# A hybrid decoder block on eight cores: six pieces of work change places in the queues of four engines

## The chip, the cores and the metric

The kernel is one launch of one program on 8 cores of a Trainium2 chip. Each core has TensorE (PE, matrix products), VectorE (DVE), ScalarE (ACT), GpSimd (POOL) and SyncE (SP, which here only starts DMA transfers). Each engine works through its own list of instructions in the order in which the program writes them, and waits at semaphores for the others. The metric is the device time of the slowest core in microseconds (us), lower is better.

## The reference

For a sequence of 2048 tokens of width 1024 the reference computes one layer of a hybrid decoder, all in float32:

```python
h = rms_norm(x, norm1_w)
hq, hf, hi, hg, fq, fk, fv, ff = split(h @ w_in)
f = lb + (1 - lb) * sigmoid(hf)                 # lb: softmax over depth, cumulated, less its first row
S_t = diag(f_t) S_{t-1} + (1 - f_t) i_t^T       # HGRN2, 4 heads of 128, chunkwise
o_a = rms_norm(S_t^T q_t, hgrn_norm_w) * silu(hg)
qh, kh = rms_norm(fq, q_norm_w) / 8, rms_norm(fk, k_norm_w)      # FoX, 8 heads of 64
c = cumsum(log_sigmoid(ff + bias))
o_b = softmax(causal(qh kh^T + c_t - c_s)) @ fv
x = x + concat(o_a, o_b) @ w_out
x = x + relu(rms_norm(x, norm2_w) @ w_up) ** 2 @ w_down
```

## The kernel before

Each core owns two of the 16 tiles of 128 tokens (one early, one late) and computes what these need of the earlier 14 tiles by itself, so the cores exchange nothing. Every large product is made in three passes: an operand is split into a rounded high part and the remainder, its low part, and TensorE adds high times high, high times low and low times high (L116 to L118; on the first use of a weight group L334, L335 and L339). For this, each weight tile is loaded by SP into a raw slot, cut into its high part by ScalarE (`cut_hi`, L251) and into its low part by VectorE (`cut_lo`, L266). A weight group is 1024 rows by 512 columns, in four pairs of row tiles. A raw slot is loaded anew only when the low part of its last user is cut; the ring has five slots, so the load of a pair waits for the low cut of the pair five places before it.

The first pass projects. Its weight groups come in the order HQ and HG (recurrence queries, output gates), FQ (attention queries), HF0 (forget gates of the own tiles), FK (attention keys), FV (attention values with the eight gate columns), then HI and HF for the recurrence. For the two own tiles TensorE goes through HQ, HG, FQ, HF0 and FK pair by pair as the weights come, then `job(FV, 0)` and `job(FV, 1)`; after that it goes through the other 14 tiles, and from there on no weights are missing.

Queries and keys are normed head by head in these steps: ScalarE squares a tile (`square_heads`, L767), VectorE weighs it with the norm's weights (`weigh_heads`, L901) and sums the squares (L904), GpSimd makes the root (`rstd_of_heads`, L730 to L734), VectorE multiplies (`norm_heads`, L910), TensorE turns the tile over (`turn`, L1082), ScalarE and VectorE split the turned tile. In the lists, `turn(0)` stands behind HF0 and `turn(1)` behind the second pair of FK; `turn(TURNS)`, that of the first own keys, between `job(FV, 0)` and `job(FV, 1)`. VectorE's list also has the recurrence queries (`recurrence_query`, L873), the lower bounds (`lower_bounds`, a reciprocal, L954; `lower_bounds_left`, L958 to L962), which the forget gates need later (`forget`), and the output gates (`output_gate`, L879 and L882).

At the end of the first pass the attention gates' logarithms are made: ScalarE's `log_sigmoid`, VectorE's `gate_sums`, TensorE's `gate_products` in the midst of `job(HI, 1)`.

The second pass runs 14 steps `s` of the recurrence beside the attention of 8 heads. In each, ScalarE makes the logarithm of the forget gates and its high part (`high_logs`, L1371), GpSimd the low part (`low_logs`, L1311), and TensorE sums both (`sums`, L1747 and L1748). Around the last step VectorE also cuts the low parts of the output weights OUT0 (L261), the turned mix (`low_mix`, L1562) and the last head's scores (`score`, L1536); the scores and turned tiles share a ring of three PSUM banks, so that the third score product waits for the first to be read, and the fourth for the second. Then come the output projection and the feed-forward layer, in which TensorE is never short of work.

## Time and profile before

| | |
|---|---|
| time, median of 3 runs | 752.57 us (749.32, 752.57, 812.97) |
| the profiled execution's own time | 749.09 us |
| its span on the slowest core (core 1) | 747.3 us |
| spans of the eight cores | 744.1 to 747.3 us |
| TensorE busy on core 1 | 729.5 us, 98% of the span |
| VectorE, ScalarE, GpSimd busy | 60%, 53%, 22% of the span |
| granted TensorE clock | 0.999 to 1.000 of full speed (2.4 GHz) on every core |
| moved by DMA | 120.32 MB, 161 GB/s over the span |

The span runs from a core's first instruction to its last; the time of the execution lies 1.8 us above the longest span. A row of the timeline gives the start of an instruction from the span's start, its duration, its engine and line, what it writes and reads, and in brackets how long the engine stood idle before it and what ended the idle time. TensorE's rows overlap, since a matmul's row reaches to its modelled end while the next has begun. All rows are of core 1 unless a core is named.

### The profile page before, as it was taken

The page shows a single profiled execution, that of the slowest core. Times are in us where ns is not written, and L with a number is a line of the kernel's source. Part 1 is how long each engine was busy: PE and PEld are TensorE (multiplying, and loading weights), DVE is VectorE, ACT ScalarE, POOL GpSimd, SP SyncE. Part 2 cuts the span into 40 slices and gives each one's busy share as a digit, 9 for nine tenths or more (in the row PEclk, how much of TensorE's full clock was granted, in tenths as well). Part 3 has the DMA queues.
Part 4 walks back from the last instruction along what each step waited for, and adds up shares of the span by engine and source line. Part 5 has one row for each costly group of instructions (what it writes and reads, how often), then busy time and mean ns, then how long its engine had stood idle before and what let it go on. Part 6 is the DMA issues. An engine that isn't in the chain of part 4 may idle for free.

```text
span 747.3 us, 11380 instructions; the slowest of 8 cores (744.1 to 747.3 us)
## 1 busy us (share of the span) xinstructions
PE 729.5 (98%) x4397; PEld 638.0 (85%) x4397; DVE 449.3 (60%) x720; ACT 397.2 (53%) x589; POOL 163.7 (22%) x201
## 2 busy tenths in 40 slices
PE   5999899999999999999999999999999999999998
PEld 4777799999989887888888888888889899988996
DVE  4797746766675584564645545466777666564531
ACT  4666544443433265765757575667544656454330
POOL 1012557525253302223131322132400000000000
PEclk9999999999999999999999999999999999999999
DMA  8976575453544396566608051625236577645511
GB/s 220 279 229 200 133 248 171 127 172 125 146 152 127 110 300 192 149 170 182 184 25 216 28 156 55 157 61 162 103 128 212 184 259 234 226 144 195 177 50 56
DMA packets 57829, 120.32 MB, mean 161 GB/s; under 512 B 4016, under 2 KB 32944, under 8 KB 55856
## 3 DMA queue, kind: packets, MB, share of 16 engines
q1 hardware_dynamic: 57776, 119.59, 53.2%
q8 instruction: 35, 0.57, 0.3%
q14 instruction: 18, 0.15, 0.1%
HBM read 104.83 MB, written 14.75 MB: 160 GB/s over the span
## 4 chain that ended last, share of the span: by engine, by line
PE 86%; DMA 5%; DVE 3%; POOL 2%; ACT 1%; issue 1%; SPq 1%; DVEq 0%; ACTq 0%; POOLq 0%
PE banks L116 19%; PE banks L118 19%; PE banks L117 19%; PE banks L1901 4%; PE banks L1900 4%; PE banks L1898 4%; PE banks L1799 3%; PE banks L1813 2%; DMA r_spare<-in_weights 2%; PE banks L535 2%; PE banks L1787 2%; PE banks L1766 2%; PE banks L1790 2%; DVE w_lo L266 1%; PE banks L1820 1%; DMA p_x_tok<-in_x_tok 1%
## 5 line engine op out<-in xcount | busy, mean ns | idle before, releaser
L116 PE MATMUL banks<-w_hi,x_hi 128*128 128x512 f32 (+1 forms) x632 | 225.4, 357 | 1.5 <-DVE w_lo L266 1.5
L118 PE MATMUL banks<-w_hi,x_lo 128*128 128x512 f32 (+1 forms) x632 | 221.3, 350 | 0.0
L117 PE MATMUL banks<-w_lo,x_hi 128*128 128x512 f32 (+1 forms) x632 | 221.1, 350 | 0.0
L116 PEld LDWEIGHTS banks<-w_hi,x_hi 128*128 128x128 f32 x632 | 119.3, 189 | 17.4 <-issue 1.6
L118 PEld LDWEIGHTS banks<-w_hi,x_lo 128*128 128x128 f32 x632 | 119.0, 188 | 17.1
L117 PEld LDWEIGHTS banks<-w_lo,x_hi 128*128 128x128 f32 x632 | 119.3, 189 | 15.3
L261 DVE TENSOR_TENSOR w_lo<-raw,w_hi 128x1024 fp32r<-128x1024 f32 x48 | 56.5, 1220 | 22.4 <-ACT w_hi L246 22.1
L246 ACT CAST w_hi<-raw 128x1024 fp32r<-128x1024 f32 x48 | 47.9, 1047 | 23.4 <-DMA raw<-in_weights 12.4
L313 ACT CAST x_hi<-x_raw 128x1024 fp32r<-128x1024 f32 (+1 forms) x34 | 33.9, 996 | 41.7 <-PE banks L118 36.0
L318 DVE TENSOR_TENSOR x_lo<-x_raw,x_hi 128x1024 fp32r<-128x1024 f32 (+1 forms) x34 | 46.5, 1368 | 8.0 <-ACT x_hi L313 7.9
L251 ACT ACTIVATE w_hi<-raw,w 128x512 fp32r<-128x512 f32 x56 | 36.8, 716 | 16.0 <-DMA raw<-in_weights 13.3
L1901 PE MATMUL banks<-a_ht_hi,w_lo 128*128 128x256 f32 x160 | 45.0, 281 | 0.0
L1900 PE MATMUL banks<-a_ht_lo,w_hi 128*128 128x256 f32 x160 | 45.0, 281 | 0.0
L1898 PE MATMUL banks<-a_ht_hi,w_hi 128*128 128x256 f32 x160 | 44.9, 280 | 0.0
L266 DVE SCALAR_TENSOR_TENSOR w_lo<-raw,w,w_hi 128x512 fp32r<-128x512 f32 x56 | 38.9, 746 | 9.4 <-ACT w_hi L251 9.4
L1306 POOL TENSOR_TENSOR a_kd<-a_key,a_kd 128x512 f32<-128x512 f32 x14 | 18.1, 1294 | 117.0 <-ACT a_kd L1356 117.0
L1543 DVE TENSOR_TENSOR a_pt_lo<-banks,a_pt_hi 128x512 fp32r<-128x512 f32 x48 | 30.8, 681 | 18.5 <-ACT a_pt_hi L1384 18.5
L1520 DVE TENSOR_SCALAR a_v<-banks,rstd 128x512 f32<-128x512 f32 x14 | 10.5, 750 | 50.0 <-PE banks L118 50.0
L1376 ACT ACTIVATE a_p<-a_p,a_low 128x2048 f32<-128x2048 f32 (+1 forms) x16 | 25.3, 1580 | 21.6 <-DVE a_low L1536 21.6
L767 ACT ACTIVATE p_work<-banks,rstd 128x512 f32<-128x512 f32 x18 | 12.4, 688 | 45.8 <-PE banks L118 29.5
L261 DVE TENSOR_TENSOR a_w_lo<-raw,a_w_hi 128x1024 fp32r<-128x1024 f32 x24 | 28.1, 1220 | 13.6 <-ACT a_w_hi L246 13.5
L901 DVE TENSOR_TENSOR p_normed<-banks,small 128x512 f32<-128x512 f32 x18 | 12.4, 689 | 38.9 <-ACT p_work L767 38.9
(248 smaller groups left out, 1614.1 us busy)
## 6 DMA issues: line engine op xcount, KB each, us to landing
raw<-in_weights SPq DMA_DIRECT2D x100, 512.0 KB, 5.6
x_raw<-in_x_t SPq DMA_DIRECT2D x30, 512.0 KB, 4.9
p_x_tok<-in_x_tok SPq DMA_DIRECT2D x16, 512.0 KB, 5.7
keys<-p_turned SPq DMA_DIRECT2D x16, 512.0 KB, 4.1
a_cb<-gate_sums SPq DMA_DIRECT2D x8, 1024.0 KB, 6.7
kst<-keys SPq DMA_DIRECT2D x14, 512.0 KB, 6.4
values<-p_v_stage SPq DMA_DIRECT2D x16, 256.0 KB, 3.3
a_v_raw<-values SPq DMA_DIRECT2D x4, 1024.0 KB, 10.3
```

Of the source, the lines that this page charges most:

```text
L116: nc.tensor.matmul(out, l_hi, r_hi, start=first, stop=False)
L117: nc.tensor.matmul(out, l_hi, r_lo, start=False, stop=False)
L118: return nc.tensor.matmul(out, l_lo, r_hi, start=False, stop=last)
L246: nc.scalar.copy(c.w_hi[SLOT[g]][:, 2 * k:2 * k + 2, 0:BANK], c.raw[slot]).then_inc(c.w_hi_done, 1)
L251: m = nc.scalar.activation(c.w_hi[SLOT[g]][:, d, 0:BANK], c.raw[slot][:, j], ACT.Copy, scale=c.w1[:, d:d + 1])
L261: nc.vector.tensor_tensor(c.w_lo[SLOT[g]][:, 2 * k:2 * k + 2, 0:BANK], raw, c.w_hi[SLOT[g]][:, 2 * k:2 * k + 2, 0:BANK].bitcast(F32), ALU. ...
L266: m = nc.vector.scalar_tensor_tensor(c.w_lo[SLOT[g]][:, d, 0:BANK], raw[:, j], c.w1[:, d:d + 1], c.w_hi[SLOT[g]][:, d, 0:BANK].bitcast(F32 ...
L313: self.nc.scalar.copy(self.hi[:, m % 2, ds], self.raw[:, m % 2, ds]).then_inc(self.hi_done, 1)
L318: self.nc.vector.tensor_tensor(self.lo[:, m % 2, ds], self.raw[:, m % 2, ds], self.hi[:, m % 2, ds].bitcast(F32), ALU.subtract).then_inc(s ...
L1898: nc.tensor.matmul(bank, c.w_hi[SLOT[g]][:, d, hid], ht_hi[:, d, :], start=d == 0 and k % 2 == 0, stop=False, skip_group_check=True)
L1900: nc.tensor.matmul(bank, c.w_hi[SLOT[g]][:, d, hid], ht_lo[:, d, :], start=False, stop=False, skip_group_check=True)
L1901: m = nc.tensor.matmul(bank, c.w_lo[SLOT[g]][:, d, hid], ht_hi[:, d, :], start=False, stop=d == DT - 1, skip_group_check=True)
```

## The change

Nothing is computed in another way; 13 edits put steps into other places of the lists, and one step goes to another engine.

- **Lower bounds.** On VectorE the reciprocal moves from ahead of the cuts of HF0 to between its second and third pair, and the three operations of `lower_bounds_left` to behind the second cut of FK.
- **First queries.** The weighing and the sum of squares, one function before, become two (`weigh_heads`, `sum_squares`). For the first query tile both move ahead of the output gates. For the second own key tile the weighing moves ahead of the norm of the first, and its sum stays behind that. The wait count in `output_gate` follows this order.
- **First own keys' turn.** On TensorE `turn(TURNS)` moves behind the first half of `job(FV, 1)`.
- **Gates' logarithms.** `log_sigmoid` moves ahead of ScalarE's first cut of HF, `gate_sums` ahead of VectorE's first cut of HF and of `inputs(0)`.
- **Last low logarithms.** Those of the last step (`s = EARLIER - 1`) go from GpSimd to VectorE (`last_low_logs`), between the cuts of the second and third pair of OUT0; the third cut moves behind `low_mix(0)`.

```diff
--- before.py
+++ after.py
@@ -853,8 +853,8 @@
         cut_hi(nc, act, c, HI, (2, 3))
         copy_turn(TURNS + TT - 1)
         tiles.cut_hi(act, c, TT + 1)
+        log_sigmoid()
         cut_hi(nc, act, c, HF, (0,))
-        log_sigmoid()
         cut_hi(nc, act, c, HF, (1,))
         tiles.cut_hi(act, c, SECOND)
         cut_hi(nc, act, c, HF, (2, 3))
@@ -874,10 +874,11 @@
                                     ALU.mult).then_inc(c.acc_free, 1)
 
         def output_gate(n):
+
             src = bank(HG, n)
             dve.wait_ge(sig_done, n + 1)
             nc.vector.scalar_tensor_tensor(c.g_own[:, n], src, c.rstd[:, n:n + 1], sig[:, n], ALU.mult, ALU.mult).then_inc(c.acc_free, 1)
-            dve.wait_ge(c.acc_free, JOB[(HG, n)] + 1)
+            dve.wait_ge(c.acc_free, JOB[(HG, n)] + 1 + 1)
             by_head = c.g_own[:, n].rearrange("p (h e) -> p h e", h=HH)
             nc.vector.tensor_tensor(by_head, by_head, c.hgrn_w[:].unsqueeze(1).broadcast_to([P, HH, P]), ALU.mult).then_inc(g_step, 1)
 
@@ -900,6 +901,10 @@
                 dve.wait_ge(turn_ready, i - 1)
             nc.vector.tensor_tensor(heads(normed[:, i % 2]), heads(src), c.qk_w[:, w:w + 1, :].broadcast_to([P, FH, FD]),
                                     ALU.mult).then_inc(c.acc_free, 1)
+
+        def sum_squares(g, n):
+            i = norm_index(g, n)
+            dve.wait_ge(squared, i + 1)
             dve.wait_ge(head_rstd, 3 * i)
             nc.vector.tensor_reduce(qss[:], heads(work[:]), AX.X, ALU.add).then_inc(head_sums, 1)
 
@@ -989,16 +994,19 @@
         dve.wait_ge(c.dve_made, 9)
         recurrence_query(0)
         recurrence_query(1)
+        cut_lo(nc, dve, c, HF0, (0, 1))
         lower_bounds()
-        lower_bounds_left()
-        cut_lo(nc, dve, c, HF0)
+        cut_lo(nc, dve, c, HF0, (2, 3))
+        weigh_heads(FQ, 0)
+        sum_squares(FQ, 0)
         output_gate(0)
         output_gate(1)
-        weigh_heads(FQ, 0)
         cut_lo(nc, dve, c, FK, (0,))
         norm_heads(FQ, 0)
         weigh_heads(FQ, 1)
+        sum_squares(FQ, 1)
         cut_lo(nc, dve, c, FK, (1,))
+        lower_bounds_left()
         norm_heads(FQ, 1)
         cut_lo(nc, dve, c, FK, (2, 3))
         low_turn(0)
@@ -1008,9 +1016,11 @@
         forget(0)
         cut_lo(nc, dve, c, FV, (2,))
         weigh_heads(FK, 0)
+        sum_squares(FK, 0)
         cut_lo(nc, dve, c, FV, (3,))
+        weigh_heads(FK, 1)
         norm_heads(FK, 0)
-        weigh_heads(FK, 1)
+        sum_squares(FK, 1)
         forget(1)
         low_turn(1)
         tiles.cut_lo(dve, OWN)
@@ -1027,6 +1037,7 @@
             if n + 1 < TT:
                 tiles.cut_lo(dve, n + 1)
             weigh_heads(FK, n)
+            sum_squares(FK, n)
             if part in (0, 1):
                 within.dve_queries(dve, h, (within.FIRST, within.SECOND)[part])
             done = (h, 0) if part == 2 else ((n - OWN) // 3 - 1, 1) if n >= OWN + 3 and (n - OWN) % 3 == 0 else None
@@ -1047,9 +1058,9 @@
         value(TT - 1)
         gate_biased()
         tiles.cut_lo(dve, TT + 1)
+        gate_sums()
         cut_lo(nc, dve, c, HF, (0,))
         inputs(0)
-        gate_sums()
         cut_lo(nc, dve, c, HF, (1,))
         tiles.cut_lo(dve, SECOND)
         gate_padded()
@@ -1104,8 +1115,8 @@
                 turn(1)
         pe.wait_ge(ff_ready, 1)
         job(FV, 0)
+        job(FV, 1, range(DT // 2))
         turn(TURNS)
-        job(FV, 1, range(DT // 2))
         pe.wait_ge(f_step, 2)
         within.turn_tokens(pe, OWN)
         job(FV, 1, range(DT // 2, DT))
@@ -1306,7 +1317,7 @@
                 nc.gpsimd.tensor_tensor(kd[:], key[:, s % 2], kd[:], ALU.mult).then_inc(kd_done, 1)
 
         def low_logs(s):
-            if s < EARLIER:
+            if s < EARLIER - 1:
                 pool.wait_ge(lnf_hi_done, s + 1)
                 nc.gpsimd.tensor_tensor(lnf_lo[:, s % 2], lnf[:], lnf_hi[:, s % 2].bitcast(F32), ALU.subtract).then_inc(lnf_lo_done, 1)
 
@@ -1561,6 +1572,12 @@
             src = ring("mix", 0, j)[:, 0:len(MIXES[j]) * P].rearrange("p (n t) -> p n t", t=P)
             nc.vector.tensor_tensor(mix_block(mt_lo, j), src, mix_block(mt_hi, j).bitcast(F32), ALU.subtract).then_inc(mt_lo_done, 1)
 
+        def last_low_logs():
+
+            s = EARLIER - 1
+            dve.wait_ge(lnf_hi_done, s + 1)
+            nc.vector.tensor_tensor(lnf_lo[:, s % 2], lnf[:], lnf_hi[:, s % 2].bitcast(F32), ALU.subtract).then_inc(lnf_lo_done, 1)
+
         def carry_total(s):
 
             if 1 <= s < EARLIER:
@@ -1667,11 +1684,13 @@
                 inputs(s)
                 carry_total(s)
                 if s == EARLIER - 1:
-                    cut_lo(nc, dve, c, OUT0, (1, 2))
+                    cut_lo(nc, dve, c, OUT0, (1,))
+                    last_low_logs()
                 else:
                     low_probs(h, 4, 5)
         h = FH - 1
         low_mix(0)
+        cut_lo(nc, dve, c, OUT0, (2,))
         score(h, 0, 1, 2)
         low_mix(1)
         score(h, 3, 4, 5)
```

VectorE's list from the recurrence queries to the first norm, before (`w_lo1` with `small` and `one_less`: HF0 and the lower bounds; `g_own`: output gates; `p_normed` and `p_qss`: weighing and sum; `w_lo0`: FK; `r_spare` is the fifth raw slot):

```order
L873 TENSOR_SCALAR r_q_tok_66<-banks,rstd 128x512 x2
L954 RECIPROCAL small<-one_less 128x512
L958 TENSOR_TENSOR one_less<-one_less,small 128x512
L960 TENSOR_TENSOR small<-one_less 128x512
L962 TENSOR_SCALAR one_less<-small 128x512
L266 SCALAR_TENSOR_TENSOR w_lo1<-raw,w1,w_hi1 128x512 x4
L266 SCALAR_TENSOR_TENSOR w_lo1<-r_spare_68,w1,w_hi1 128x512 x2
L266 SCALAR_TENSOR_TENSOR w_lo1<-raw,w1,w_hi1 128x512 x2
L879 SCALAR_TENSOR_TENSOR g_own<-banks,rstd,p_sig_83 128x512
L882 TENSOR_TENSOR g_own<-g_own,small 128x512
```

and the same stretch now, to the norm of the first queries:

```order
L873 TENSOR_SCALAR r_q_tok_66<-banks,rstd 128x512 x2
L266 SCALAR_TENSOR_TENSOR w_lo1<-raw,w1,w_hi1 128x512 x4
L959 RECIPROCAL small<-one_less 128x512
L266 SCALAR_TENSOR_TENSOR w_lo1<-r_spare_68,w1,w_hi1 128x512 x2
L266 SCALAR_TENSOR_TENSOR w_lo1<-raw,w1,w_hi1 128x512 x2
L902 TENSOR_TENSOR p_normed_85<-banks,small 128x512
L909 TENSOR_REDUCE p_qss_87<-p_work_84 128x8
L880 SCALAR_TENSOR_TENSOR g_own<-banks,rstd,p_sig_83 128x512
L883 TENSOR_TENSOR g_own<-g_own,small 128x512
```

The first two low pairs of HF0 stand ahead of the reciprocal, and the first sum of squares ahead of the output gates, whose two other operations follow and then the first cut of FK and the norm.

VectorE's list at the last step of the recurrence, before (`a_lnf`: the carried sum; `w_lo1`: OUT0; `a_mt_lo`: turned mix; `a_p`: the last head's first score):

```order
L1520 TENSOR_SCALAR a_v_3705<-banks,rstd 128x512
L1574 TENSOR_TENSOR a_lnf_3703<-banks,a_first_3723 1x512
L261 TENSOR_TENSOR w_lo1<-raw,w_hi1 128x2x512 x2
L1562 TENSOR_TENSOR a_mt_lo_3727<-banks,a_mt_hi_3726 128x384
L1536 ISA a_p_3715,a_low_3716<-banks,a_cb_3711 128x512
```

and now:

```order
L1531 TENSOR_SCALAR a_v_3723<-banks,rstd 128x512
L1591 TENSOR_TENSOR a_lnf_3721<-banks,a_first_3741 1x512
L261 TENSOR_TENSOR w_lo1<-raw,w_hi1 128x2x512
L1579 TENSOR_TENSOR a_lnf_lo_3725<-a_lnf_3721,a_lnf_hi_3724 128x512
L1573 TENSOR_TENSOR a_mt_lo_3745<-banks,a_mt_hi_3744 128x384
L261 TENSOR_TENSOR w_lo1<-raw,w_hi1 128x2x512
L1547 ISA a_p_3733,a_low_3734<-banks,a_cb_3729 128x512
```

One instruction (`a_lnf_lo`) has come in ahead of the scores and left GpSimd's list; the two cuts of OUT0 stand apart.

## Rows read from the trace of the kernel before

**Rows 1.** The page, part 1: busy time, share of the span, instructions, core 1.

```profile
PE 729.5 (98%) x4397; PEld 638.0 (85%) x4397; DVE 449.3 (60%) x720; ACT 397.2 (53%) x589; POOL 163.7 (22%) x201
```

**Rows 2.** Cores: span and mean granted clock.

```profile
core 1: 747.3 us, clock 0.999
core 4: 746.3 us, clock 1.000
```

**Rows 3.** Timeline, TensorE, first pass: start, duration, instruction, idle before and its end.

```profile
45.62 0.39 PE L334 MATMUL banks<-w_hi,x_hi 128*128 128x512 f32 x1
45.85 0.40 PE L335 MATMUL banks<-w_hi,x_lo 128*128 128x512 f32 x1
46.77 0.73 PE L339 MATMUL banks<-w_lo,x_hi 128*128 128x512 f32 x2 [0.52 <-DVE w_lo L266]
...
58.62 0.66 PE L1082 MATMUL banks<-ident,p_normed 128*128 128x128 f32 x4 [0.95 <-DVE p_normed L910]
...
76.74 0.35 PE L116 MATMUL banks<-w_hi,x_hi 128*128 128x256 f32 x1 [1.46 <-DVE w_lo L266]
...
79.21 0.66 PE L1082 MATMUL banks<-ident,p_normed 128*128 128x128 f32 x4 [0.80 <-DVE p_normed L910]
```

**Rows 4.** Waits of TensorE on core 4: total, times, longest.

```profile
PE banks L1082 <- DVE p_normed L910: 0.8, 1, 0.8
PE banks L116 <- DVE w_lo L266: 0.6, 1, 0.6
PE banks L1088 <- DVE p_sums_ex L944: 0.4, 1, 0.4
```

**Rows 5.** Timeline, VectorE, first pass.

```profile
40.01 3.34 DVE L954 RECIPROCAL small<-one_less 128x512 f32<-128x512 f32 x1
...
45.30 2.74 DVE L266 SCALAR_TENSOR_TENSOR w_lo<-raw,w,w_hi 128x512 fp32r<-128x512 f32 x4
...
52.77 0.69 DVE L882 TENSOR_TENSOR g_own<-g_own,small 128x512 f32<-128x512 f32 x1
...
53.98 0.68 DVE L904 TENSOR_REDUCE p_qss<-p_work 128x8 f32<-128x512 f32 x1
...
57.87 0.69 DVE L910 TENSOR_TENSOR p_normed<-p_normed,p_qrs 128x512 f32<-128x512 f32 x1 [1.89 <-POOL p_qrs L734]
...
63.58 1.41 DVE L266 SCALAR_TENSOR_TENSOR w_lo<-raw,w,w_hi 128x512 fp32r<-128x512 f32 x2
...
75.19 1.40 DVE L266 SCALAR_TENSOR_TENSOR w_lo<-raw,w,w_hi 128x512 fp32r<-128x512 f32 x2
```

**Rows 6.** Timeline, ScalarE, first pass.

```profile
39.76 2.63 ACT L251 ACTIVATE w_hi<-raw,w 128x512 fp32r<-128x512 f32 x4 [0.84 <-DMA raw<-in_weights]
...
71.39 1.34 ACT L251 ACTIVATE w_hi<-raw,w 128x512 fp32r<-128x512 f32 x2 [4.37 <-DMA raw<-in_weights]
```

**Rows 7.** Chain that ended last: start, duration, the fourth value pair's load.

```profile
65.01 6.36 DMA raw<-in_weights
```

**Rows 8.** Weight loads issued from 24 to 80 us, core 1; the fourth value pair, core 0.

```profile
DMA to landing us min/median/max: 3.5/7.5/11.5
DMA to landing us min/median/max: 3.6/3.6/3.6
```

**Rows 9.** Stretch 65 to 72 us: engines' busy times, clock, DMA share, GB/s.

```profile
65.00:72.00 7.00, 7.00 (x38) 5.91 (x37) 6.96 (x12) 1.98 (x4) 0.00 (x0) 1.00 0.68 156
```

**Rows 10.** Timeline, TensorE, last step of the recurrence.

```profile
523.52 0.50 PE L1747 MATMUL banks<-a_lnf_hi,carry_r 128*128 128x512 f32 x1 [1.09 <-POOL a_lnf_lo L1311]
...
525.11 0.40 PE L1787 MATMUL banks<-kst,q 128*128 128x512 f32 x1
```

**Rows 11.** Timeline, GpSimd, last step: the low logarithms.

```profile
520.88 2.59 POOL L1311 TENSOR_TENSOR a_lnf_lo<-a_lnf,a_lnf_hi 128x512 fp32r<-128x512 f32 x1 [0.84 <-ACT a_lnf_hi L1371]
```

**Rows 12.** Timeline, VectorE, last step.

```profile
520.00 2.34 DVE L261 TENSOR_TENSOR w_lo<-raw,w_hi 128x1024 fp32r<-128x1024 f32 x2
...
522.73 0.67 DVE L1536 CUSTOM_DVE_ANT_0 a_p<-banks,a_cb 128x512 f32<-128x512 f32 x1
```

## Prediction, made before the changed kernel was run

> **What bounds the kernel now.** I read the page's busy times first, then the spans by core, then TensorE's timeline wherever it stood idle, and only then the other engines around those places. TensorE is busy for 729.5 of 747.3 us [rows 1, 2], so the reader should look for what is left: some 18 us, most of it ahead of the first product and behind the last, which is not touched. What an edit can win is one of the few waits between. In the first pass on core 1 there are four [rows 3]: at 46.77 for a low part of HF0, at 58.62 for the normed first queries, at 76.74 for the fourth low pair of the values, at 79.21 for the normed first own keys. Between there and the end of the gates core 1 has none; core 4 has one of 0.4 us at the gates' products and no wait at the first two places [rows 4]. In the second pass one counts, at 523.52, for the last low logarithms [rows 10].
>
> An idle time is less than the delay. Two products in a row start 0.23 us apart, but each row lasts 0.39, so the trace calls TensorE busy for 0.16 us after the next could have begun [rows 3]. At 46.77 the delay is 46.77 - 45.85 - 0.23 = 0.69 us, against 0.52 idle. I add 0.16 to each of the others: 1.11, 1.62 and 0.96 in the first pass, 1.25 in the second, 5.6 us together on core 1.
>
> **The change, part by part.**
>
> *Lower bounds.* Before, the reciprocal starts at 40.01 and lasts 3.34 us, and with the three operations behind it holds the first cut of HF0 until 45.30 [rows 5]. Now the cuts come first; ScalarE starts on their high parts at 39.76 and needs 2.63 for two pairs [rows 6], so the first low pair is done at about 42.5 and the second at 43.8. TensorE asks at 46.1. The 0.69 is gone. Reciprocal and the other two pairs follow to 43.8 + 3.3 + 2.7 = 49.8. The three operations left over (about 1.9 us, 45.30 less the reciprocal's end) come back behind FK's second cut; there they lie beside GpSimd's root of the second queries.
>
> *First queries.* Weighing and sum take 1.2 us, so the sum ends at 51.1 instead of 54.66 [rows 5]. From the sum's end to the norm GpSimd needs 3.2 us (54.66 to 57.87), which gives 54.3. VectorE meanwhile makes the four gate operations and the first FK cut, 2.8 and 1.4 us, so it comes to the norm at 55.2 and ends at 55.9. TensorE asks at 58.62 - 1.11 - 0.69 = 56.8. The 1.11 is gone, with 0.9 us to spare; if that cover went, each microsecond of lateness would come back in full. Behind it the list is 55.9, weighing and sum 57.1, second FK cut 58.4, the lower bounds' rest 60.3 (GpSimd answers at the same time), norm 61.0. The third FK cut thus starts at about 60.9 instead of 63.58 [rows 5], 2.7 us earlier. The output gates end at 53.9, half a microsecond later than before (52.77 + 0.69); FK's first products next need what they release, behind the turn asked for at 56.8, so that costs nothing.
>
> *What is late next.* SP's queue loads the fourth value pair when the third FK pair is cut, at 65.01 now [rows 7], so at 62.3 then. It took 6.36 us to land; taking the same, it lands at 68.7. From the landing to the end of TensorE's wait the trace shows 76.74 - 71.37 = 5.37 us, through ScalarE's cut, which waited 4.37 us for it [rows 6], the square, VectorE's weighing and sum, and the cut at 75.19 [rows 5]; the order of that chain is unchanged. So the pair is there at 74.0. TensorE asks at 76.74 - 1.62 - 0.69 - 1.11 = 73.3. Of 1.62 there remains 0.7; I take 0.9 won, in bounds of 1.62 won (a landing in 3.6 us, as on core 0 [rows 8]) and a loss (a landing like the slowest row's 11.5, below).
>
> *First own keys' turn.* It moves behind half a value job. Twelve products of that job take 79.21 - 0.96 - 76.74 = 1.51 us, the half has 24, so 3.0. The turn is asked for at 74.0 + 1.5 + 3.0 = 78.5. The sum behind which GpSimd starts ends at 72.4, the norm is made at 72.4 + 3.2 + 0.7 = 76.3. The 0.96 is gone. The half job now needs the banks of both own key tiles, so the second weighing was moved ahead of the first norm: it ends 0.7 us behind the low pair of 74.0, and TensorE needs 1.5 from there.
>
> *Gates' logarithms.* On core 1 nothing waits for them; on core 4 TensorE does for 0.4 us idle [rows 4], 0.56 with the overlap. One VectorE cut and one product lie ahead of the sums no longer, over 2 us, so I take all of it as won there. The high cut of HF that comes later has the rest of `job(HI, 1)` as cover.
>
> *Last low logarithms.* GpSimd needs 2.59 us from 520.88 [rows 11]. VectorE's subtraction of two 128x512 tiles in SBUF lasts 0.69 (the norm of rows 5). It stands behind one cut of OUT0, half of 2.34 from 520.00 [rows 12], and the high part is there at 520.8, so it ends at 521.9; TensorE asks at 523.52 - 1.25 = 522.3. The 1.25 goes, but the scores behind come later: the first starts at 522.73 + 0.65 = 523.4 and is read at 524.1, while the third score product, freed of the wait, asks at 525.11 - 1.25 = 523.9 [rows 10], and the fourth, which waits for the second score (0.75 more), about 0.25 after that again. I take 0.55 given back and 0.7 won, in bounds of 0 and 1.25, nearer the middle as both ends come from the same rows.
>
> **Sum.** Core 1: 0.69 + 1.11 + 0.9 + 0.96 + 0.7 = 4.4, so 742.9. Core 4 has only the later waits: 0.8 + 0.6 + 0.4 idle [rows 4], with 0.16 each 2.3, and 0.7: 3.0 from 746.3 [rows 2], so 743.3, which becomes the slowest. The span shrinks by 4.0 us. The profiled execution took 749.09 us with its span of 747.3, so **745.1 us**. That execution lies 0.2 below the lowest and 3.5 below the median of the runs shown; such a scatter belongs into the upper side of the range.
>
> **Rivals.**
>
> *Loads are the bound.* If the queue hands out a fixed rate, issuing 2.7 us earlier changes nothing, the pair lands at 71.4 and TensorE's wait ends at 76.74 as before. Then the first two gains only lengthen the third wait, and core 1 keeps 0.96 + 0.7 = 1.7: 747.4 us. For it: the same load took 6.36 us on core 1 and 3.6 on core 0 at the same time [rows 7, 8]. Against: in that stretch the DMA engines are busy 0.68 of the time at 156 GB/s, with two loads under way [rows 9]. The Trainium skill (HBM Reference, Specifications) has the two cores of a pair share one stack, some 358 GB/s for each; by that rule earlier loads of one core only meet its neighbour's, and the time would be this rival's. The trace does not bear it out, as 156 GB/s is under half of that share. 17%.
>
> *VectorE becomes the bound at the last step.* If the scores lose all that the logarithms win, core 4 gains 2.3 and core 1 3.7: slowest 744.0, 745.8 us. For it: VectorE is only 0.4 us away from the first score after the cuts [rows 12]; against it: TensorE has other products between the third score and the sums. 20%.
>
> *Slower than before.* The loads FK2 to FV0 now go out sooner and closer together, and the fourth value pair could land as slowly as the slowest load of that part, 11.5 us [rows 8]: at 73.8, with TensorE going on at 79.2. Its wait is then 5.9 instead of 1.62, a loss of 4.2 against 3.5 won elsewhere: 749.9 us. It decides from a landing 10.7 us behind the issue. Against it: the 11.5 belongs to the start, when many loads were queued; here two are. 4%.
>
> **How the numbers follow.** Forecast 57%, the rivals 17, 20 and 4, 2 for what I have not seen. The best case (all of 1.25, no wait left at the values) makes core 4 gain 3.5: 744.6. The range is 743.0 to 750.5: below it a run luckier than the profiled one, above it the rivals to 749.9 and the forecast with the scatter of 3.5 us. All cases lie within 1% of the time before, and a measurement of this kernel tells about 2% from no change, so: faster by over 2% 0.01, within 2% 0.97, slower 0.02.
>
> **What would show it.** Right: no TensorE idle row ahead of HF0's first low product, ahead of the first turn and ahead of the turn of the own keys; at most 0.7 us ahead of the fourth value pair on core 1; no wait for `a_lnf_lo`, but short ones of TensorE for the last head's third and fourth score. The first sum of squares ends near 51, the third FK cut starts near 61, the load of the fourth value pair goes out near 62.3. Core 4's gates' products follow without idle time. Wrong: a value wait ending at 76.7 again (the loads), waits of over 1.2 us at the last scores, or a span that shrinks by less than 2 us although these waits are gone, which would mean that a later DMA returns them.

## The result, and the profile after

The changed kernel takes 745.97 us (median of seven runs, 745.34 to 805.07), the kernel before in the same company 749.81 (a company is a set of kernels run in turn on one chip). The ratio of the runs compared is 0.9948, with a 95% interval of 0.9934 to 0.9963: faster by half a per cent, which is within the 2% that the forecast counts as no change. The few runs that lie 10 us and more above the rest, here and below, show a lower granted clock on one die and are left out of every comparison.

The profiled execution took 746.13 us, with a span of 744.4. Page part 1, for core 4, the slowest (it answers to [rows 1]), and spans with granted clock ([rows 2]):

```profile
PE 729.1 (98%) x4397; PEld 639.1 (86%) x4397; DVE 450.3 (60%) x721; ACT 397.4 (53%) x589; POOL 162.3 (22%) x200
```

```profile
core 1: 740.5 us, clock 0.999
...
core 4: 744.4 us, clock 1.000
core 5: 744.3 us, clock 0.999
core 6: 741.7 us, clock 1.000
core 7: 743.6 us, clock 1.000
```

One instruction has gone from GpSimd to VectorE. Core 1, the slowest before, is now the fastest; core 4 gained only 1.9 us.

TensorE on core 1 at the three places of [rows 3] (start, duration, instruction; an idle time would stand in brackets), and on core 0 at the fourth value pair:

```profile
45.54 0.63 PE L339 MATMUL banks<-w_lo,x_hi 128*128 128x512 f32 x2
56.21 0.60 PE L1093 MATMUL banks<-ident,p_normed 128*128 128x128 f32 x4
76.97 0.60 PE L1093 MATMUL banks<-ident,p_normed 128*128 128x128 f32 x4
```

```profile
74.67 0.36 PE L116 MATMUL banks<-w_hi,x_hi 128*128 128x256 f32 x1 [1.19 <-DVE w_lo L266]
```

HF0's low part, the first turn and the own keys' turn carry no bracket any more. The value pair's wait is gone on core 1 and has appeared on core 0, which had none.

VectorE on core 1 ([rows 5]): first cuts of HF0, reciprocal, first sum, first norm, third cut of FK, fourth cut of the values.

```profile
40.59 2.74 DVE L266 SCALAR_TENSOR_TENSOR w_lo<-raw,w,w_hi 128x512 fp32r<-128x512 f32 x4 [0.72 <-ACT w_hi L251]
43.24 3.35 DVE L959 RECIPROCAL small<-one_less 128x512 f32<-128x512 f32 x1
...
49.66 0.68 DVE L909 TENSOR_REDUCE p_qss<-p_work 128x8 f32<-128x512 f32 x1
...
54.36 0.69 DVE L915 TENSOR_TENSOR p_normed<-p_normed,p_qrs 128x512 f32<-128x512 f32 x1
...
60.69 1.41 DVE L266 SCALAR_TENSOR_TENSOR w_lo<-raw,w,w_hi 128x512 fp32r<-128x512 f32 x2
...
70.57 1.40 DVE L266 SCALAR_TENSOR_TENSOR w_lo<-raw,w,w_hi 128x512 fp32r<-128x512 f32 x2
```

The last step of the recurrence on core 1: VectorE's low logarithms, and TensorE at the third and fourth score, with the product ahead of each ([rows 10 to 12]).

```profile
515.24 0.67 DVE L1579 TENSOR_TENSOR a_lnf_lo<-a_lnf,a_lnf_hi 128x512 fp32r<-128x512 f32 x1
```

```profile
517.65 0.39 PE L118 MATMUL banks<-w_hi,a_mt_lo 128*128 128x512 f32 x1
518.18 0.50 PE L1806 MATMUL banks<-kst,q 128*128 128x512 f32 x1
518.52 0.40 PE L1809 MATMUL banks<-kst,q 128*128 128x512 f32 x1
518.98 0.50 PE L1806 MATMUL banks<-kst,q 128*128 128x512 f32 x1
```

Starts 0.23 us apart would be the pitch; 0.53 and 0.46 leave delays of 0.30 and 0.23 us where about 1.3 stood ahead of the carry product.

What is larger than in the profile of the kernel before lies elsewhere. Waits of TensorE on core 4, and on core 7 with ScalarE's behind them (total, times, longest):

```profile
PE banks L1806 <- DMA kst<-keys: 1.9, 1, 1.9
```

```profile
PE banks L116 <- DVE p_normed L902: 1.3, 1, 1.3
PE banks L1806 <- DMA kst<-keys: 0.9, 1, 0.9
...
ACT p_x_tok L761 <- DMA p_x_tok<-in_x_tok: 11.1, 1, 11.1
```

Two late loads: the last columns of the first head's keys hold the first score near 289 us, and the third token tile (`p_x_tok`), for which ScalarE waits 11.1 us up to 101.4, holds a product near 106.8.

**A table by stretch.** TensorE runs the same 4397 entries in every kernel here, so the time between the starts of two of them can be set against the shortest that any core of any kernel showed. What a core has above that is its loss in the stretch. Mean over the eight cores of one profiled run, in us; the stretches between those listed lose 0.00 to 0.15:

```
stretch (entries of TensorE)     before   changed  changed, once more
to the first turn (0-200)          1.91      0.54      0.69
values, own keys (200-420)         1.87      0.19      0.19
third token tile (420-640)         0.02      0.40      0.50
gates (1560-1600)                  0.15      0.00      0.00
first score (1600-1700)            0.28      0.90      0.54
last low logarithms (2980-3050)    0.95      0.02      0.02
sum of these                       5.18      2.05      1.94
```

The four edited places win 4.1 us, and two places that the change does not touch lose 1.0 more than in the profile of the kernel before (0.38 and 0.62; 0.74 in the second profile). The stretch of the first score has two tight places: the keys near 289 us, and a tile of x near 275.

How much of that 1.0 the change brings in is less sure than it looks. A kernel below that has the first pass of the kernel before ("logarithms alone") loses 0.46 and 0.14 at the same two places, so against that profile the changed kernel loses 0.7 and 0.4 more there. The late loads belong to the kernel before as well, and come and go from one execution to the next.

### The profile page after: what moved, and what is told of

Same layout as the page of the kernel before. It is cut to its first block, busy times and chain, and to the rows that moved or that the text cites. A ratio compares the mean times of both kernels' runs of the same rounds, so it can differ in the third digit from the quotient of the medians.

```text
span 744.4 us, 11397 instructions; the slowest of 8 cores (740.5 to 744.4 us)
## 1 busy us (share of the span) xinstructions
PE 729.1 (98%) x4397; PEld 639.1 (86%) x4397; DVE 450.3 (60%) x721; ACT 397.4 (53%) x589; POOL 162.3 (22%) x200
## 4 chain that ended last, share of the span: by engine, by line
PE 96%; DMA 2%; DVE 1%; ACT 0%; SPq 0%; issue 0%; DVEq 0%
PE banks L116 21%; PE banks L118 21%; PE banks L117 21%; PE banks L1920 4%; PE banks L1919 4%; PE banks L1917 4%; PE banks L1818 3%; PE banks L1832 2%; PE banks L334 2%; PE banks L535 2%; PE banks L339 2%; PE banks L335 2%; PE banks L1806 2%; PE banks L1809 2%; PE banks L1785 2%; PE banks L1839 2%
## 5 line engine op out<-in xcount | busy, mean ns | idle before, releaser
L246 ACT CAST a_w_hi<-raw 128x1024 fp32r<-128x1024 f32 x24 | 24.4, 1048 | 23.4 <-DMA raw<-in_weights 18.2
```

The source lines that it names most:

```text
L246: nc.scalar.copy(c.w_hi[SLOT[g]][:, 2 * k:2 * k + 2, 0:BANK], c.raw[slot]).then_inc(c.w_hi_done, 1)
```

## Experiments

My theory: the time is the sum of TensorE's waits, each edit takes its own away, and late loads on one core of each pair give part back. Rivals: the loads alone set the front; the scores take back the logarithms; the late loads are one loss that moves, not several.

One time is the slowest of eight cores and scatters by 1 us, so beside the median of the runs compared (six of the changed kernel's seven) and the ratio stands the mean of all eight spans over those runs, with its standard error, and the mean span of the earlier and the later core of each pair (0 and 1, 2 and 3, and so on).

```
kernel                       time    ratio  95% interval      mean of spans  earlier  later
before (4 companies)        749.5 to 750.1                    745.6 to 746.0 (earlier 744.1 to 744.5, later 747.1 to 747.5)
changed                     745.75  0.9948  0.9934 to 0.9963  742.5 +-0.1      741.5  743.6
changed, once more          747.55  0.9965  0.9954 to 0.9977  743.0 +-0.2      741.8  744.3
logarithms back             748.38  0.9971  0.9953 to 0.9990  743.8 +-0.1      742.4  745.1
logarithms alone            748.97  0.9992  0.9981 to 1.0002  744.8 +-0.1      743.2  746.3
lower bounds back           746.77  0.9965  0.9949 to 0.9982  743.1 +-0.2      741.8  744.4
first weighing back         748.20  0.9974  0.9959 to 0.9990  743.7 +-0.2      742.0  745.4
own keys' turn back         747.37  0.9969  0.9957 to 0.9981  743.4 +-0.1      742.1  744.6
gates' logarithms back      746.75  0.9964  0.9947 to 0.9982  742.9 +-0.3      741.6  744.2
last keys early             745.94  0.9944  0.9928 to 0.9961  742.5 +-0.1      741.7  743.4
HI later                    745.88  0.9953  0.9935 to 0.9970  742.8 +-0.2      741.7  743.8
three load edits            747.13  0.9966  0.9952 to 0.9980  743.1 +-0.2      742.0  744.1
two load edits              744.89  0.9934  0.9917 to 0.9951  741.9 +-0.2      741.3  742.5
two load edits, again       744.11  0.9925  0.9910 to 0.9940  741.5 +-0.2      740.8  742.1
```

The changed kernel itself differs by 1.8 us in time and 0.5 in the mean of the spans from one company to the other, so an edit's effect below some 0.5 us is not resolved by these columns unless both kernels ran in one company.

The table by stretch, one profiled run of each (first turn, values, third tile, first score, logarithms):

```
logarithms back         0.78  0.29  0.51  0.97  0.94
logarithms alone        1.58  1.81  0.46  0.14  0.02
lower bounds back       1.36  0.21  0.32  0.38  0.03
first weighing back     1.60  0.88  0.01  0.46  0.02
own keys' turn back     0.76  1.53  0.50  0.77  0.02
gates' logarithms back  0.59  0.31  0.59  0.35  0.03
last keys early         0.87  0.04  1.07  0.00  0.02
HI later                0.94  0.13  0.01  1.78  0.01
three load edits        0.91  0.17  0.01  2.04  0.02
two load edits          0.67  0.25  0.01  0.13  0.02
two load edits, again   0.75  0.21  0.01  0.02  0.02
```

### The changed kernel once more

> The changed kernel as it is, beside the two others of this call, for a second profile of it. Both theories: no wait at 46, 58, 79 and ahead of the gates' products, and the stage with the last low logarithms 11.3 us on every core. My theory of the rest: one core of each pair ends 2 to 3 us behind its neighbour, and the waits at 74, 106, 275 and 289 stand on the later core, not on the same cores as in the first profile; 746.0 us. Rival (the waits belong to fixed cores, by their distance or their data): they stand on cores 4, 5, 7 and 2 again.

Measured: the waits at 46, 58 and 79 us and ahead of the gates' products are gone on all eight cores. Cores 0, 3, 5 and 7 are the later ones here, and every wait of the late loads stands on one of them; in the first profile the later ones were 0, 2, 4 (5 just behind it, with the same wait) and 7. So it is mostly one core of a pair, and not always the same; fixed cores are ruled out.

### Last low logarithms: back, and alone

```diff
-            if s < EARLIER - 1:
+            if s < EARLIER:
-                    cut_lo(nc, dve, c, OUT0, (1,))
-                    last_low_logs()
+                    cut_lo(nc, dve, c, OUT0, (1, 2))
-        cut_lo(nc, dve, c, OUT0, (2,))
```

> The changed kernel with the last low logarithms back on GpSimd and the cuts of OUT0 in one piece. My theory: on every core TensorE waits 1.1 us again (1.25 in start to start) ahead of the last carry product near 520 us, the two short waits that stand there now (0.30 ahead of the third score, 0.22 ahead of the fourth) shrink to the 0.2 of before, and GpSimd's subtraction lasts 2.6 instead of nothing; net 0.7 to 1.0 us later, 746.8 against 746.0. Rival (the scores take back all): the last product comes at the same time, 746.0, and the third and fourth score then show that they need what the wait gave.

> The kernel before with the low logarithms' edit alone (VectorE makes the last ones between the two cuts of OUT0). My theory: the stage with them takes 11.3 instead of 12.25 us on every core, 0.92 us, and nothing else changes, so the mean of the eight spans and the time fall by 0.9: 748.7 against 749.6. Rival (the first scores behind give it back): the next stage grows from 9.24 us or the one after it by as much, and the time stays at 749.6.

GpSimd and TensorE on core 1 of the kernel with the logarithms back:

```profile
517.20 2.59 POOL L1322 TENSOR_TENSOR a_lnf_lo<-a_lnf,a_lnf_hi 128x512 fp32r<-128x512 f32 x1 [0.83 <-ACT a_lnf_hi L1382]
```

```profile
519.84 0.51 PE L1764 MATMUL banks<-a_lnf_hi,carry_r 128*128 128x512 f32 x1 [1.08 <-POOL a_lnf_lo L1322]
```

The wait is back at its old size on every core, and the stretch loses 0.94; the mean of the spans rises by 0.8 to 1.3. Alone, the edit takes the same stretch from 12.25 to 11.32 us on every core and the mean of the spans down by 0.8 (745.6 to 744.8). Its time gains only 0.08%, in an interval that reaches no change: a slowest core says little of a part this small. The rival, that the scores take back all, is out.

The same run shows the late load at the third token tile in a kernel whose first pass has none of the edits. Two cores have it; on core 4 ScalarE waits up to 9.7 us for `p_x_tok`, VectorE behind it, and TensorE stands idle:

```profile
PE banks L116 <- DVE p_normed L901: 1.3, 1, 1.3
```

### First weighing back

```diff
-        weigh_heads(FQ, 0)
-        sum_squares(FQ, 0)
         output_gate(0)
         output_gate(1)
+        weigh_heads(FQ, 0)
+        sum_squares(FQ, 0)
```

> The changed kernel with weighing and sum of the first queries back behind the four gate operations. My theory: the first sum ends near 53.9 instead of 51, the norm near 57.0 instead of 56, TensorE waits 0.1 to 0.5 us again ahead of the first turn on the later core of each pair, and the loads of the last FK and of the value pairs go out 0.5 to 1.5 us later, which makes no wait at the fourth value pair where it lands in 3.6 us and one of 1 to 2 us where it needs 6. Time +0.2 to +0.5, 746.3. Rival (the loads are the bound): the fourth value pair lands at the same time as in the changed kernel although it is asked for later, so the wait there is the same, 1.4 us on one core or none, and the first turn's is the only change.

Missed in size. TensorE on core 7 at the first turn, with VectorE's first cut of HF0 on that core:

```profile
59.46 0.66 PE L1093 MATMUL banks<-ident,p_normed 128*128 128x128 f32 x4 [2.41 <-DVE p_normed L915]
```

```profile
42.98 2.74 DVE L266 SCALAR_TENSOR_TENSOR w_lo<-raw,w,w_hi 128x512 fp32r<-128x512 f32 x4 [2.54 <-ACT w_hi L251]
```

HF0 came 2.4 us later here than on core 1 above (42.98 against 40.59; 43.69 on core 1 of this run), and then most of the 2.8 us of the output gates' operations shows at the turn: 2.58 us on core 7, 2.31 on core 1, none on the other six. On core 5 the fourth value pair, asked for at 63.9 and landed in 6.5 us, cost 2.40. The mean of the spans rises by 0.7 to 1.2. The edit pays on the core whose loads are late, and there more than a profile of luckier loads showed.

### Lower bounds back

```diff
-        cut_lo(nc, dve, c, HF0, (0, 1))
         lower_bounds()
-        cut_lo(nc, dve, c, HF0, (2, 3))
+        lower_bounds_left()
+        cut_lo(nc, dve, c, HF0)
```

> The changed kernel with all four operations of the lower bounds back ahead of the cuts of HF0. My theory: the cuts of HF0 end 1.0 us later, TensorE waits 0.45 to 0.7 us again near 46 on the cores whose HF0 lands late (two or three of eight), the first norm comes 1 us later and TensorE waits up to 0.5 near 58 on these; nothing else changes, since the three operations no longer stand behind the second cut of FK and the third cut comes as early as now. The slowest core +0.3 to +0.8: 746.5. Rival (that place is covered by the loads): no wait at 46, time as the changed kernel, 746.0.

Waits of TensorE on its core 7:

```profile
PE banks L339 <- DVE w_lo L266: 1.6, 1, 1.6
```

Six of eight cores delay at HF0's low part, by 0.28 to 1.75 us, more of them than expected; none delays at the first turn. The stretch to the first turn loses 1.36, against 0.54 and 0.69. The time, 746.77, lies between the changed kernel's two (745.75 and 747.55), and the mean of the spans 0.1 to 0.6 above its two, so the cost of 0.3 to 0.8 that I expected is seen at its place but not resolved in the time.

### Own keys' turn back

```diff
-        job(FV, 1, range(DT // 2))
         turn(TURNS)
+        job(FV, 1, range(DT // 2))
```

(and the second weighing behind the first norm again)

> The changed kernel with the turn of the first own keys back ahead of the half value job, and the second weighing behind the first norm. My theory: TensorE waits 0.9 us (0.8 idle) ahead of that turn on every core, from the products after the first turns to the next token's the stage grows from 34.3 to 35.2, and the time by 0.9: 746.9. Rival (the wait only shifts what a late load would cost): on cores where a later load makes TensorE wait near 106 or 289 that wait shrinks by as much, and the time stays within 0.3 of 746.0.

On seven cores TensorE delays there, by 0.62 to 0.96; on core 4 not. The stretch is 0.9 to 1.5 longer on the five of them without a late value pair, and the mean of the spans rises by 0.3 to 0.8. The rival's trade with later waits is not seen: third tile and first score lose 1.27 together, the changed kernel 1.30 and 1.04.

### Gates' logarithms back

```diff
-        log_sigmoid()
         cut_hi(nc, act, c, HF, (0,))
+        log_sigmoid()
...
-        gate_sums()
         cut_lo(nc, dve, c, HF, (0,))
         inputs(0)
+        gate_sums()
```

> The changed kernel with the gates' logarithms and sums back behind the first high and low cut of HF. My theory: TensorE waits 0.5 to 0.6 us ahead of the gates' products near 275 on the cores that are late in their pair (two of eight before) and nothing elsewhere; the gates' sums are stored up to 2 us later, so the last columns of the keys are asked for later too, and the first score's wait near 289 grows by 0.5 to 1.5 on the later cores; time +0.5 to +1.0: 746.7. Rival (the x tile of the second pass is what is late there): the wait at 275 is the one of the changed kernel, 0.6 to 0.8, and the time stays.

TensorE on core 6, the only core with the wait:

```profile
272.94 0.49 PE L1099 MATMUL banks<-p_gate,later 128*128 128x128 f32 x2 [0.40 <-DVE p_sums_ex L949]
```

Within 0.3 of the changed kernel by the mean, so the cost is not resolved; the expected growth of the first score's wait is not seen. How large the term can be, the kernel with the logarithms alone shows, whose gates have the old order. Its core 4, the slowest at 748.2, had HF's load late: ScalarE's cut waited 4.61 us for it, the logarithms stood behind that cut, and TensorE waited for them:

```profile
PE banks L1088 <- DVE p_sums_ex L944: 2.2, 1, 2.2
```

### Last keys early, and HI later: one late load cured

```diff
         tiles.load(sp, SECOND + 1)
+        c.wait_turns(sp)
+        head_keys.load(sp, 0, slice(S - 2 * P, S))
         sp.wait_ge(gl_act, 4)
```

> The changed kernel with one edit on SP's list: the last 256 columns of the first head's keys are loaded ahead of the wait for the gates' sums, not behind their store. My theory (late loads on one core of each pair give back part of what the change wins): issued at 273 instead of 281 they land by 282, the waits of the first score product near 289 (2.06 us on core 4, 1.39 on core 5, 1.08 on core 7, 0.48 on core 2) are gone and the slowest core ends 1.0 to 1.8 us earlier: 744.6. Rival (the DMA is full in 260 to 280, so one early load makes another late): the x tile, the last low parts or the gates' sums land later by as much and a wait of 0.5 to 2 us appears between 273 and 292; time 745.5 to 746.5. Second rival: the gates' sums themselves land at 289 and VectorE's first score waits for them; TensorE then stands behind VectorE at the fourth score and keeps the time.

```diff
-        load_group(sp, c, inp["weights"], HI)
         for n in range(OWN, LAST):
...
             store_v(n)
+            if n == OWN + 1:
+                load_group(sp, c, inp["weights"], HI)
```

> The changed kernel with one edit on SP's list: the four loads of the HI weights (2 MB, wanted near 250 us) go out one stage of the token loop later, behind the second token tile's loads. My theory: ScalarE's wait for the third token tile's values (11 us up to 112 on core 7) falls under 4 us, and TensorE's waits near 106 us (1.51 on core 7, 0.79 on core 5, 0.34 on core 2) are gone; core 7 and core 5 end 0.8 to 1.5 us earlier, the slowest core (4, which has none there) the same: 745.5 to 746. Rival (these waits come from VectorE or ScalarE order, not from the loads): the waits at 106 stay within 0.3 us of what they are.

Each edit does what it says. With the keys early, the stretch of the first score takes 21.45 us on all eight cores; with HI later, that of the third tile takes 33.23 on all eight. The stretch 90 to 101 us on core 7 of the changed kernel, and then with HI later (length; busy times and counts of PE, weight loads, VectorE, ScalarE, GpSimd; clock, DMA share, GB/s):

```profile
90.00:101.00 11.00, 11.00 (x71) 9.85 (x71) 5.55 (x14) 0.32 (x1) 3.30 (x5) 1.00 1.01 316
```

```profile
90.00:101.00 11.00, 11.00 (x72) 9.85 (x71) 6.68 (x15) 6.07 (x17) 7.28 (x12) 1.00 0.54 133
```

But neither clearly lowers the mean of the spans (742.5 and 742.8, the changed kernel's 742.5 and 743.0). In the profiles the untouched place has grown: with the keys early, TensorE's wait at the third tile reaches 2.4 us on core 3; with HI later, the wait for the keys 2.0 on core 7:

```profile
PE banks L116 <- DVE p_normed L904: 2.4, 1, 2.4
```

```profile
PE banks L1807 <- DMA kst<-keys: 2.0, 1, 2.0
```

Third tile and first score together lose 1.07 and 1.79, against 1.30 and 1.04 in the two profiles of the changed kernel. My theory, in which each late load costs its own wait, forecast 744.6 with the keys early, and 745.94 was measured; with HI later it let the slowest core stay, and 745.88 says nothing. The theory is not shown, but not refuted either: what one cure is worth is no more than the changed kernel's two companies differ by, and the profile with HI later is that of the slowest of its eight runs (748.71 us), so its 1.78 need not be typical. The places that the rivals named fell: with the keys early no wait stands between 273 and 292, with HI later none near 106.

### Three load edits

```diff
-        head_keys.load(sp, 0, slice(0, S - 2 * P))
-        head_keys.load_queries(sp, 0)
         load_group(sp, c, inp["weights"], HF, (0, 1))
...
         load_group(sp, c, inp["weights"], HF, (2, 3))
+        head_keys.load(sp, 0, slice(0, S - 2 * P))
+        head_keys.load_queries(sp, 0)
```

(with their two waits, on top of the two edits above)

> The changed kernel with three edits on SP's list: the last columns of the first head's keys ahead of the gates' sums, HI's four loads one stage later, and the first head's other keys and queries behind all loads of HF, so that HF and the x tile have the queue first. Theory A (each late load costs its own wait): no wait over 0.3 us near 106, 275 and 289 on any core; the stage with the third token tile takes 33.2 us and the one with the first score 21.45 on all eight cores; what is left is the fourth value pair (up to 1.4 on a core); slowest core 742.5 to 743.0, time 744.5. Theory B (the two cores of a pair meet at the first tight load, one of them loses 2 us and is then out of step, so the loss is the same wherever the tight load stands): the waits at these three places are gone, but one core of each pair loses 1.5 to 2.5 us at another load, the fourth value pair near 74 or those near 57, and the time stays at 745.7 to 746.2.

A failure of its own making. Waits on core 2:

```profile
DVE a_p L1548 <- DMA a_cb<-gate_sums: 6.3, 1, 6.3
...
PE banks L1807 <- DVE a_low L1548: 2.2, 1, 2.2
```

The gates' sums now stand behind the moved loads and the last keys, VectorE's first score waits 6.3 us for them, and TensorE runs out of banks. The first score loses 2.04; nothing about A or B follows.

### Two load edits, the sums' store not held up

```diff
         sp.wait_ge(gl_act, 4)
         sp.dma_start(cum_out, cb_t[:]).then_inc(c.cum_stored, 16)
...
+        c.wait_turns(sp)
+        head_keys.load(sp, 0, slice(S - 2 * P, S))
         sp.wait_ge(c.cum_stored, 16)
```

(with HI's loads one stage later)

> The changed kernel with two edits on SP's list: HI's four loads one stage later, and the last columns of the first head's keys during the flight of the gates' sums' store, ahead of its end (the other keys stay ahead of HF, the sums' store is not held up). Theory A (each late load costs its own wait): the stage with the third token tile takes 33.2 us on all eight cores and the one with the first score 21.45 to 22; mean of the eight spans 0.8 us below the changed kernel, slowest core 742.5 to 743, time 744.5 to 745. Theory B (the cores of a pair meet at the first tight load and the loser stays 2 us behind wherever that is): these waits are gone or small, but one core of each pair loses as much at the fourth value pair near 74 or the x tile near 275; mean of the spans as the changed kernel within 0.3, time 745.7 to 746.3.

> The kernel with both load edits once more, for more runs of it. Theory A (both places had to be cured together): again 33.2 us for the stage with the third token tile and 21.45 to 22.5 for the one with the first score, the spans of a pair within 1.5 us of each other, 744.9 us, 0.993 of the kernel before. Rival (the three runs that the last comparison rests on were lucky): 746 to 747.5, as the changed kernel in the same company, with one core of each pair 2 to 3 us behind.

SP's queue on core 4 of the changed kernel, and of the second run of this one:

```profile
277.12 0.32 SPq L693 DMA_DIRECT2D gate_sums<-p_cb_t  x1
280.54 0.32 SPq L1261 DMA_DIRECT2D a_cb<-gate_sums  x1
280.95 1.41 SPq L570 DMA_DIRECT2D kst<-keys  x2
```

```profile
278.39 0.32 SPq L694 DMA_DIRECT2D gate_sums<-p_cb_t  x1
278.81 1.10 SPq L570 DMA_DIRECT2D kst<-keys  x2
280.71 0.33 SPq L1262 DMA_DIRECT2D a_cb<-gate_sums  x1
```

The keys go out 0.4 instead of 3.8 us behind the sums' store. Both waits are gone on every core; the two stretches lose 0.14 and 0.03 together, the 0.14 from 0.96 us on core 5 at the tile of x near 275. The first comparison rests on three runs, 2.7 us under the changed kernel in the same company (744.89 against 747.55). The second, on five, gives 744.11 and 0.9925, with an interval that touches the one of the changed kernel's first company and lies clear of the second's. This version beats both kernels. The later core of a pair is 1.2 to 1.3 us behind instead of 2.1 to 2.5. What theory A expects comes out for the two together: the two stretches lose 0.9 to 1.3 less than in the changed kernel, and the mean of the spans falls by 1.1 in the same company (743.0 to 741.9). For one alone it is not shown.

## Why the prediction came out as it did

**Place by place** the change wins what the steps say, or more.

- *Lower bounds, first queries.* On core 1 the sum ends at 50.3 (forecast 51.1), the norm starts at 54.4 (55.2), the third FK cut at 60.7 (60.9), and TensorE turns without a wait at 56.2. To the first turn core 1 won 49.70 - 47.37 = 2.33 us, against 1.80 forecast.
- *Fourth value pair.* The load is the second of the first row below (core 1), then the row of core 0; ScalarE's cuts behind show when they landed.

```profile
57.59 4.86 SPq L235 DMA_DIRECT2D raw<-in_weights  x2
...
65.72 1.34 ACT L251 ACTIVATE w_hi<-raw,w 128x512 fp32r<-128x512 f32 x2 [2.11 <-DMA raw<-in_weights]
```

```profile
63.31 0.33 SPq L235 DMA_DIRECT2D raw<-in_weights  x1
...
69.32 1.34 ACT L251 ACTIVATE w_hi<-raw,w 128x512 fp32r<-128x512 f32 x2 [4.49 <-DMA raw<-in_weights]
```

  On core 1 it went out at 62.1 (forecast 62.3), but landed at 65.7, not 68.7: it took 3.6 us instead of the 6.36 that I carried over, and the cut came at 70.57 instead of 72.6. So the 0.7 that should have stayed on core 1 stayed nowhere there; core 0 got 1.35, issued at 63.3 and landed 6 us later. The mean over the cores answers the rival of the loads: the stretch lost 1.87 before and 0.19 now.
- *Own keys' turn.* Gone on every core, and back on seven of eight when the edit is undone.
- *Gates.* 9.50 to 8.93 on core 4: 0.57 against 0.56.
- *Last logarithms.* 0.93 won instead of 0.7. The term mis-sized was what the scores give back: 0.30 + 0.23, less the 0.21 that stood at the fourth score before, so some 0.3 to 0.4 and not 0.55. The rival that VectorE becomes the bound at the last step is out.

**The step that failed** is the sum by core: "core 4 has only the later waits", 3.0 won, slowest at 743.3. Core 4 won its terms (2.1 at the values, 0.57 at the gates, 0.93 at the logarithms) and lost 2.62 more in the stretch of the first score than before, where it had lost 0.25 (2.06 now at the keys, 0.64 at the tile of x); its span fell by 1.9 only because TensorE's first product came 0.9 earlier. Core 1 won 6.8 instead of 4.4: of the 2.4 more, 0.5 came up to the first turn, 1.1 at the values and own keys, 0.2 at the logarithms and 0.7 at the first score, which no edit touches. I read one profile as if each core had its own waits. Which core of a pair is behind changes from run to run, and it is mostly that one that waits at the tight loads. Of 4.1 us won at the edited places 0.4 to 1.0, by the profile taken for before, went to two loads, wanted at 106 and 289 us. The text named that sign ("a later DMA returns them") for a shrinkage under 2 us; it was there at a shrinkage of 2.9.

The forecast of 745.1 lies 0.9 under the median of 745.97, as the mean of the slowest spans does: 744.25 over six runs, against 743.3. That it came so close is in part luck. It started from a profile whose slowest span, 747.3, is 0.7 to 1.5 below the mean of the kernel before in its companies (748.0 to 748.8). And the 4.0 us forecast as won agree with the medians of the first company (749.76 to 745.75), but not with those of the second (749.81 to 747.55, 2.3 us).

**Left open.** That a pair out of step meets less at the later loads, so that a cure of one place only moves the collision to the next, fits some of the tables, but was not shown: the traces of two cores are not set against one clock here. A run with one core of a pair held back was not tried.

## What to carry to other kernels

Take the terms of a sum from all cores of a profile and not from the slowest alone, and set the time between the same two entries of the bound engine's list against the shortest that any core shows: where no load is late the loss by stretch repeats to some 0.02 us, while a time scatters by 1. Where a load is late it scatters too, so take more than one profile of either kernel before calling a wait new. When an edit off the loads wins less than its waits, look further down for loads that are the next limit, and try to cure them together: here the two cures paid, and what one alone earns was lost in the scatter. And let no small store that others wait for stand behind a bulk load in the same queue.

## What the runs showed of the hardware

GpSimd's low logarithms lasted 1.27 to 1.30 us at thirteen steps of the kernel before and 2.59 at the last, where VectorE cuts OUT0 [rows 11, 12]; with the logarithms back it was 2.59 again. At two of the thirteen steps, 436 and 505 us, VectorE stood idle meanwhile. VectorE paid nothing: two cuts took 2.34 us beside GpSimd, one takes 1.20 without it. The Trainium skill (GPSIMD Engine Reference, Specifications) has GpSimd share its SBUF interfaces with VectorE, in contention with VectorE's instructions on two SBUF inputs. The trace agrees, and here only GpSimd slowed.

In the stretch 90 to 101 us shown above and in this one (core 7 of the changed kernel) the core's DMA engines were busy the whole time, at 316 and 270 GB/s:

```profile
260.00:272.00 12.00, 12.00 (x69) 10.40 (x68) 10.68 (x21) 7.84 (x14) 0.00 (x0) 1.00 1.02 270
```

The Trainium skill (HBM Reference, Specifications) names some 358 GB/s as a core's share of its stack. The means of these two stretches lie below that, with the engines already busy all the time; whether the engines waited for the memory meanwhile, the traces do not show.
